# Eleven sorted expert places instead of thirteen, and the first block's rows selected on chip by TensorE

## The chip, the cores and the metric

One core of one Trainium2 chip. The metric is the device time of one execution in microseconds (us), the median of several runs. The kernel before: 1241.75 us (three runs, 1241.37 to 1243.92).

## What is computed

A decoder trunk of two layers over 512 tokens of width 1024. Layer 0 mixes the tokens by a Mamba-2 scan, layer 1 by sparse attention; behind each mixer stands a mixture of experts (MoE), which is what the change is in. Cut to it:

```python
def hierarchical_moe(h, w_group, b_group, w_expert, b_expert, w1, w3, w2):
    t = h.reshape(-1, d)
    g_prob = jax.nn.softmax(t @ w_group + b_group)
    g_val, g_idx = lax.top_k(g_prob, 1)                      # one group of four
    e_logits = (t @ w_expert + b_expert).reshape(-1, 4, 4)
    in_group = jnp.take_along_axis(e_logits, g_idx[:, :, None], axis=1)[:, 0]
    e_val, e_idx = lax.top_k(in_group, 2)                    # two of its four experts
    e_w = jax.nn.softmax(e_val, axis=-1) * g_val
    ...
    hid = silu(einsum('td,edf->tef', t, w1)) * einsum('td,edf->tef', t, w3)
    out = einsum('tef,efd->td', hid * combine[..., None], w2)
```

Sixteen experts, each with w1 and w3 (1024x256) and w2 (256x1024), all in float32, 1.05 MB each. 512 tokens with two experts each make 1024 rows per layer.

## The kernel before

**Blocks and places.** The chosen rows of each layer are sorted by expert into blocks of 128 rows. A place is a fixed run of rows in them, for one expert: `FIRST_ROWS` and `ITEM_ROWS` (L60, L62) give their sizes, `LOAD_AT` their first rows, and `SIDES[b]` (L72) lists which places lie in block b. There are `LOADS` = 19 places per layer and `RUNS` = 11 blocks. The first six places belong to experts 0 to 5, whose weights are loaded before the routing is known. The other thirteen ("items") go to experts in the order of how many rows they have left: on VectorE the kernel sorts the experts by that count, and item n takes the expert of rank `ITEM_RANK[n]`. What fits no place goes to an overflow block, of which up to 14 can run under a condition.

**Weights.** Six cells in SBUF hold an expert each, and place j uses cell `RING[j % 6]`. Cell 4 keeps its w1 and w3 in the tile `xn`, which holds the normed rows before the MoE. SyncE issues all loads in program order (`moe_loads`, L523): the six first experts, then, with the expert numbers read from the sorted table, each item's w1 and w3 as soon as TensorE has done the up product of the last block that uses the cell's former weights (`LAST_BLOCK`, semaphore `pe_h`), and its w2 after the down product (`pe_o`), in the order that `W2_AFTER` writes out.

**A block.** GpSimd gathers the block's 128 rows from a copy of the normed rows in HBM by an indirect DMA (L737), TensorE turns them by eight transposes (`turn_rows`, L1141), VectorE writes the first half of the turned columns with scale and shift (`turned`, L2333) and ScalarE the second (L1681). TensorE then makes the up product: for each of the eight parts of the contraction one matmul per side, into the side's own rows of a PSUM bank (`up_part`, L1169). ScalarE and VectorE make the gated hidden rows, TensorE turns them, and the down product (`down`, L1194) has four parts per side. VectorE scales the result and ScalarE stores it to HBM, from where GpSimd gathers each token's two rows at the end; the last block's rows go by a matmul from SBUF instead.

```python
for k in ks:
    for _, s, rows in sides(n):
        last = mm(bank[2 + par][rows, :], xgT[par][:, k, rows], w13[s][:, :, k, :], k, KD)
```

A matmul whose rows are 32, 64 or 128 wide stands in the trace as a tile of 128*32, 128*64 or 128*128, and a float32 matmul as two passes, so as two records. The places of before give the blocks: 4 x 32 rows (block 0), 2 x 64 (block 1), 128 (2 to 4), 4 x 32 (5), 128 (6, 7), 2 x 64 (8 to 10).

**Order of the routing on VectorE** (`moe`, L2216): choice of group and experts; ranks (with TensorE); the slot of each token for the first places (`row_of`, L2242, which ends with rounding to a block); the choice matrices from which TensorE makes the row indices of blocks 0 and 1 (`row_choice`, L2250); the indices, which release the first two gathers; the sort of the experts (L2268 to L2288); the expert weights of the router (`choice_weights`); the columns of block 0; the slots and choice matrices of the items (`item_places`); the indices of all other blocks; hidden of block 0; columns of block 1. TensorE meanwhile runs matmuls of no use (`busy`, L1100) in some of its waits, and `item_rows` (the items' index matmuls) between the sixth and the seventh part of block 0's up product. ScalarE waits for the first indices, then does columns of block 0, two exponentials, the tanh of block 0 and the columns of block 1.

Of the kernel before, what the change touches and what calls it, by code (L numbers as in the profile page):

```python
# [20 lines left out]
ALU = mybir.AluOpType  # L21
# [3 lines left out]
P = 128  # L25
D = 1024
# [33 lines left out]
FIRST_ROWS = (32,) * 4 + (64,) * 2  # L60
ITEM_RANK = (0, 1, 10, 11, 12, 2, 3, 4, 5, 6, 7, 8, 9)
ITEM_ROWS = (256, 160) + (32,) * 3 + (128,) * 2 + (64,) * 6  # L62
# [7 lines left out]
W2_AFTER = (2, 4, 5, 5, 5, 6, 8, 10, 10, 12, 12, 12, 12)  # L70
RING = (0, 1, 2, 5, 3, 4)
# [4 lines left out]
assert FIRST_ROWS == (32,) * 4 + (64,) * 2 and ITEM_RANK == (0, 1, 10, 11, 12, 2, 3, 4, 5, 6, 7, 8, 9)  # L76
assert LOAD_AT[FIRST] == FIRST_RUNS * P and LOAD_AT[LOADS] == RUNS * P and sorted(ITEM_RANK) == list(range(ITEMS))
# [13 lines left out]
    "xn_stored": 16 * NT, "rt_in": 80, "pe_rt": 1, "d_g": 1, "d_e": 1, "a_r": 2, "d_m": 2, "pe_rank": 1, "d_r": 4 * NT,  # L91
# [31 lines left out]
def build(nc, t):  # L123
    with ExitStack() as ctx:
# [62 lines left out]
        def normed_columns(i):  # L187

            return late_hT if i == 3 else hT

# [129 lines left out]
        R2 = yo[0].rearrange("p (n r) -> p n r", n=8)  # L320
        Bm, Bm2 = mv(8, FIRST_RUNS), mv(8, NB - FIRST_RUNS)
# [14 lines left out]
        pick = [slot[1][:, c * 512:(c + 1) * 512] for c in range(2)]  # L336
# [95 lines left out]
        def _(sp):  # L432
# [83 lines left out]
            load_expert(0, 2, 2)  # L516
            load_w2(0, 2, 2)
            for e in range(2):
                sp.wait_ge(sem("pe_wo"), 3 + e)
                load_expert(0, e, e)  # L520
                load_w2(0, e, e)

            def moe_loads(l):  # L523
                if l == 0:
                    load_up(0, 3, 5, 1)
                    load_w2(0, 3, 5)
                    store_rows(0, 0)
                    store_rows(0, 1)
                    sp.wait_ge(sem("pe_wo"), CT // 2 - 2 + NT)
                    load_up(0, 3, 5, 0)  # L530
                    load_w2(0, 4, 3)
                    store_rows(0, 2)
                    store_rows(0, 3)
                    sp.wait_ge(sem("xn_stored.0"), count("xn_stored.0", 16 * NT))
                    sp.wait_ge(sem("pe_rt.0"), count("pe_rt.0", 1))
                    load_expert(0, 4, 3)
                    sp.wait_ge(sem("n_tr.1"), count("n_tr.1", KD))
                    load_expert(0, 5, 4)
                    load_w2(0, 5, 4)
                else:  # L540
                    sp.wait_ge(sem("pe_pv"), 8)
                    load_up(1, 3, 5, 0)
                    for tt in range(3):
                        store_rows(1, tt)
                    sp.wait_ge(sem("pe_xo"), 2 * NT)
                    load_expert(1, 2, 2)
                    load_up(1, 3, 5, 1)
                    load_w2(1, 2, 2)
                    store_rows(1, 3)
                    load_w2(1, 3, 5)  # L550
                    load_w2(1, 4, 3)
                    sp.wait_ge(sem("xn_stored.1"), count("xn_stored.1", 16 * NT))
                    sp.wait_ge(sem("n_tr.3"), count("n_tr.3", KD))
                    sp.wait_ge(sem("gath1_0"), 16)
                    load_expert(1, 5, 4)
                    load_w2(1, 5, 4)
# [49 lines left out]
            for e in range(2):  # L606
                load_expert(1, e, e)
                load_w2(1, e, e)
            load_expert(1, 4, 3)
# [10 lines left out]
        def _(pool):  # L620
# [111 lines left out]
            def moe(l):  # L732
# [11 lines left out]
                for b in range(RUNS):  # L744
                    if b == FIRST_RUNS:
                        pool.wait_ge(sem(f"d_idx.{l}"), count(f"d_idx.{l}", 2))
                    gather(b)
# [33 lines left out]
        def _(pe):  # L781
# [323 lines left out]
            def moe(l):  # L1105
# [22 lines left out]
                busy(1)  # L1128
# [3 lines left out]
                last.then_inc(sem(f"pe_idx.{l}"), 1)  # L1132

# [7 lines left out]
                def turn_rows(b):  # L1141

                    par = b % 2
                    pe.wait_ge(sem(f"gath{l}_{par}"), 16 * (b // 2) + 16)
                    for hh in range(2):
                        if due(b):
                            pe.wait_ge(sem(f"t_ev{hh}.{l}"), count(f"t_ev{hh}.{l}", b))
                        for k in range(4):
                            kk_ = hh * 4 + k
                            last = pe.transpose(bank[hh][:, k * P:(k + 1) * P], xg[par][:, kk_:D:KD], ident[:])  # L1150
                        last.then_inc(sem(f"pe_t.{l}"), 1)
# [54 lines left out]
                busy(4)  # L1206
                pe.wait_ge(sem(f"d_idx.{l}"), count(f"d_idx.{l}", 1))
                if l == 0:
                    pe.wait_ge(sem("a_late.0"), count("a_late.0", 1))
                turn_rows(0)  # L1210
                busy(2)
                up_begin(0, 6)
                item_rows()
                up_part(0, range(6, KD)).then_inc(sem(f"pe_h.{l}"), 1)
                turn_rows(1)
# [254 lines left out]
        def _(act):  # L1470
# [184 lines left out]
            def moe(l):  # L1655
# [25 lines left out]
                def turned(b):  # L1681
# [5 lines left out]
                    for k in range(4):  # L1687
                        act.activation(xgT[par][:, 4 + k, :], bank[1][:, k * P:(k + 1) * P], ACT.Identity,  # L1688
# [21 lines left out]
                act.wait_ge(sem(f"d_idx.{l}"), count(f"d_idx.{l}", 1))  # L1710
                turned(0)
                act.wait_ge(sem(f"d_g.{l}"), count(f"d_g.{l}", 1))
# [3 lines left out]
                gate_tanh(0)  # L1716
                turned(1)
# [133 lines left out]
        def _(dve):  # L1851
# [308 lines left out]
            def routing_constants():  # L2160
# [4 lines left out]
                dve.memset(less_first[:, 0:4], -32.0)  # L2165
                dve.memset(less_first[:, 4:6], -64.0)
                dve.tensor_scalar(first_at[:, 0:4], iota[:, 0:4], 32.0, None, ALU.mult)
                dve.tensor_scalar(first_at[:, 4:6], iota[:, 0:2], 64.0, float(P), ALU.mult, ALU.add)
                dve.tensor_copy(item_rank[:, 0:2], iota[:, 0:2])
                dve.tensor_copy(item_rank[:, 2:5], iota[:, 10:13])  # L2170
                dve.tensor_copy(item_rank[:, 5:13], iota[:, 2:10])
                dve.tensor_copy(item_rank[:, 13:], iota[:, 13:NE])
# [43 lines left out]
            def moe(l):  # L2216
# [25 lines left out]
                def row_of():  # L2242

                    tt_(picked, M, past.unsqueeze(1).broadcast_to([P, 2, NT, NE]), ALU.mult)
                    red(slf, picked, ALU.add)
                    ts_(nearest, slf, -0.5 * (P - 1), TO_BLOCK, ALU.add, ALU.add)
# [3 lines left out]
                def row_choice(into, chosen, first_block, many):  # L2250
# [10 lines left out]
                row_of()  # L2261
                row_choice(R, Bm, 0, FIRST_RUNS)
                dve.memset(xg[1], 0.0)
                dve.wait_ge(sem(f"pe_idx.{l}"), count(f"pe_idx.{l}", 1))
                dve.tensor_scalar(idx[:, 0:FIRST_RUNS], bank[5][:, 384:384 + FIRST_RUNS], float(SEQ), None, ALU.add)
                dve.drain().then_inc(sem(f"d_idx.{l}"), 1)

                stt(key, tot, float(NE), keybase, ALU.mult, ALU.add)  # L2268
                dve.drain()
                tt_(at_rank, rep(key, NE), bc(key, NE), ALU.is_gt)  # L2270
                red(order, at_rank, ALU.add)
                tt_(at_rank, bc(order, NE), rep(item_rank, NE), ALU.is_equal)
                tt_(perm_rows[0:1], at_rank[0:1].rearrange("p e n -> p n e")[:, 0:ITEMS, :], rep(iota[0:1, 0:NE], ITEMS), ALU.mult)
                red(permf[0:1], perm_rows[0:1], ALU.add)
                dve.tensor_copy(permi[0:1], permf[0:1])
                dve.drain().then_inc(sem(f"over_ids.{l}"), 1)
                tt_(looked, at_rank.unsqueeze(1).broadcast_to([P, 2, NE, NE]),
                    item_table[:].unsqueeze(2).broadcast_to([P, 2, NE, NE]), ALU.mult)
                red(item, looked, ALU.add)
                tt_(over, tot, less_first, ALU.add)  # L2280
                tt_(over, over, item[:, 1], ALU.subtract)
                ts_(over, over, 0.5 * (P - 1), TO_BLOCK, ALU.add, ALU.add)
                ts_(over, over, -TO_BLOCK, 0.0, ALU.add, ALU.max)
                dve.tensor_tensor_scan(base2[:, 1:], ones[:, 0:NE], over, float(RUNS * P), ALU.mult, ALU.add)
                dve.drain()
                tt_(to_item, item[:, 0], first_end, ALU.subtract)
                tt_(to_over, base2[:, 0:NE], item[:, 0], ALU.subtract)
                tt_(to_over, to_over, item[:, 1], ALU.subtract)  # L2288

                def item_places():  # L2290
# [8 lines left out]
                    row_of()  # L2299
                    row_choice(R2, Bm2, FIRST_RUNS, NB - FIRST_RUNS)  # L2300

# [31 lines left out]
                def turned(b):  # L2333
# [4 lines left out]
                    for k in range(4):  # L2338
                        dve.tensor_scalar(xgT[par][:, k, :], bank[0][:, k * P:(k + 1) * P], acol[:, i, k:k + 1],
# [49 lines left out]

                choice_weights()  # L2390
                turned(0)
                item_places()
                item_indices()
                hidden(0)
                turned(1)
# [255 lines left out]
```

## Time and profile before

| | us |
|---|---|
| median of three runs | 1241.75 |
| the profiled execution, its time | 1239.62 |
| its span | 1237.9 |
| first MoE, from the router's logits to the last down product | 577 to 742 |
| second MoE, likewise | 1052 to 1216 |

The profile is one execution on the one core. Times in rows are us from the start of the span unless marked ns. PE is TensorE's matmuls, PEld its weight loads, DVE VectorE, ACT ScalarE, POOL GpSimd, SP SyncE; a q behind a name is the engine's sequencer. PEclk is the share of TensorE's full clock (2.4 GHz) that was granted: 0.50 is 1.2 GHz. L784 is a line of a helper through which most matmuls go, so their tile and stretch tell which they are. What follows `<-` in brackets ended the idle time before the instruction. Ends of matmuls are modelled; their starts are what to read.

### The profile page before, as it was taken

Reading aid. Unit: us, or ns where it says so; the run is one execution under the profiler, and the core shown is the slowest. Engines: PE = TensorE matmul, PEld = TensorE weight load, DVE = VectorE, ACT = ScalarE, POOL = GpSimd, SP = SyncE. Lnnn points to the kernel's source line nnn. Section 1 sums busy time; section 2 is a strip of 40 time slices with the busy share of each in tenths; the row PEclk is TensorE's granted clock in tenths of the full one; section 3 lists DMA queues with packets and bytes.
Section 4 is the critical chain, followed back from the end, with each engine's and each line's share of the span. In section 5 each row is a group of like instructions: output and inputs, shape, how many; then the busy total and the mean of one; then the engine's idle time right before and its main releaser. Section 6 shows DMA issues by size and latency. Waiting matters only on the chain.

```text
span 1237.9 us, 15413 instructions
## 1 busy us (share of the span) xinstructions
PE 1156.8 (93%) x4959; PEld 619.4 (50%) x4959; DVE 665.7 (54%) x1474; ACT 361.7 (29%) x913; POOL 183.9 (15%) x285
## 2 busy tenths in 40 slices
PE   4999999999999999998899979999889999899977
PEld 3565666656666555445344424443554444444422
DVE  2368677676776754437643317138875434743224
ACT  2134444444444422002112114112254542012210
POOL 1012232322323223000100021101110000100002
PEclk9999999999999999999999989999999999999988
DMA  9940985527255172478599969100191004799985
GB/s 324 360 136 19 331 271 196 198 75 262 89 191 211 63 294 113 164 317 341 218 420 422 420 266 326 39 0 1 32 312 65 1 1 163 267 419 422 420 343 200
DMA packets 99549, 269.57 MB, mean 218 GB/s; under 512 B 17517, under 2 KB 50589, under 8 KB 84752
## 3 DMA queue, kind: packets, MB, share of 16 engines
q1 hardware_dynamic: 81088, 233.07, 50.3%
q10 hardware_dynamic: 12912, 19.43, 4.8%
q0 software_dynamic: 5472, 16.14, 3.7%
q8 instruction: 37, 0.61, 0.2%
q14 instruction: 40, 0.33, 0.1%
HBM read 255.56 MB, written 24.71 MB: 226 GB/s over the span
## 4 chain that ended last, share of the span: by engine, by line
PE 64%; issue 12%; DVE 9%; DMA 7%; DVEq 3%; ACT 2%; POOL 1%; SPq 1%; POOLq 0%; ACTq 0%
PE bank L784 51%; DMA wts<-in_moe_w 5%; PE bank L959 2%; DVE work L1866 2%; DMA work<-in_ada_w 1%; PE bank L1263 1%; DVE wts L1866 1%; POOL work L774 1%; PE bank L1150 1%; PE bank L1398 1%; PE bank L1385 1%; DVE work L1855 1%; PE bank L967 1%; DVEq L1881 1%; ACT work L1473 1%
## 5 line engine op out<-in xcount | busy, mean ns | idle before, releaser
L784 PE MATMUL bank<-wts 128*128 128x512 f32 (+1 forms) x1312 | 456.3, 500 | 0.7 <-DVE work L1866 0.5
L784 PE MATMUL bank<-wts,work 128*128 128x512 f32 (+2 forms) x1088 | 381.3, 599 | 8.0 <-DVEq L2341 4.7
L784 PEld LDWEIGHTS bank<-wts 128*128 128x128 f32 x1312 | 244.4, 190 | 176.0 <-issue 159.9
L784 PEld LDWEIGHTS bank<-wts,work 128*128 128x128 f32 (+2 forms) x1088 | 141.2, 158 | 183.3 <-issue 170.9
L784 PE MATMUL bank<-work 128*64 128x512 f32 (+4 forms) x368 | 132.0, 551 | 15.8 <-DMA wts<-in_moe_w 10.3
L1473 ACT ACTIVATE work<-bank 128x512 f32<-128x512 f32 (+2 forms) x123 | 65.1, 547 | 189.3 <-PE bank L784 114.2
L1866 DVE SCALAR_TENSOR_TENSOR work<-work 128x512 f32<-128x512 f32 (+5 forms) x125 | 94.6, 758 | 27.5 <-ACT work L1770 19.2
L1866 DVE SCALAR_TENSOR_TENSOR work<-work,bank 128x256 f32<-128x256 f32 x54 | 22.6, 419 | 127.3 <-ACT work L1697 106.3
L1866 DVE SCALAR_TENSOR_TENSOR wts<-wts,cond 128x1024 f32<-128x1024 f32 x68 | 87.9, 1292 | 4.1
L784 PEld LDWEIGHTS bank<-work 128*64 128x64 f32 (+2 forms) x368 | 42.7, 148 | 61.8 <-issue 52.1
L1697 ACT ACTIVATE work<-bank 128x256 f32<-128x256 f32 x22 | 8.5, 384 | 212.3 <-PE bank L784 212.3
L741 POOL DMA_INDIRECT work<-xn_rows,work x22 | 22.2, 1010 | 211.3 <-PE bank L1150 149.6
L705 POOL TENSOR_TENSOR work<-work 128x256 f32<-128x256 f32 x32 | 27.8, 868 | 170.1 <-DVE work L2109 126.6
L2358 DVE TENSOR_TENSOR work<-bank,work 128x512 f32<-128x512 f32 x22 | 15.2, 692 | 66.2 <-PE bank L784 66.0
L666 POOL TENSOR_TENSOR rstd<-ssq,expo 128x1 f32<-128x1 f32 x16 | 10.4, 653 | 254.3 <-ACT ssq L1483 254.3
L1688 ACT ACTIVATE work<-bank,modcol,acol 128x128 f32<-128x128 f32 x88 | 33.1, 457 | 49.7 <-PE bank L1150 49.7
L784 PE MATMUL bank<-xn,work 128*64 128x512 f32 (+1 forms) x96 | 42.6, 594 | 2.8 <-DMA wts<-in_moe_w 2.8
L1607 ACT ACTIVATE work<-work 128x128 f32<-128x128 f32 x128 | 40.4, 387 | 1.2 <-DMA work<-running_sums 1.2
L1479 ACT ACTIVATE xn<-x_res 128x1024 f32<-128x1024 f32 x16 | 16.8, 1051 | 81.6 <-DVE x_res L2158 65.2
L1817 ACT ACTIVATE xn<-xn,work 128x128 f32<-128x128 f32 (+3 forms) x64 | 35.1, 550 | 19.1 <-DVE work L2573 19.1
L1629 ACT ACTIVATE work<-work 128x256 f32<-128x256 f32 x32 | 13.3, 417 | 90.0 <-POOL work L707 90.0
L2569 DVE CUSTOM_DVE_ANT_0 xn<-bank,work 128x128 f32<-128x128 f32 (+3 forms) x64 | 27.6, 487 | 22.0 <-PE bank L1398 18.0
(267 smaller groups left out, 1313.4 us busy)
## 6 DMA issues: line engine op xcount, KB each, us to landing
wts<-in_moe_w SPq DMA_DIRECT2D x78, 1024.0 KB, 19.0
wts<-in_ada_w SPq DMA_DIRECT2D x10, 4096.0 KB, 13.4
work<-in_moe_w SPq DMA_DIRECT2D x24, 1024.0 KB, 23.5
wts<-in_ssd_w_in SPq DMA_DIRECT2D x15, 1024.0 KB, 10.5
xn<-in_moe_w SPq DMA_DIRECT2D x12, 1024.0 KB, 23.7
slot_rows<-work ACTq DMA_DIRECT2D x20, 512.0 KB, 8.1
wts<-in_ssd_w_in SPq DMA_DIRECT2D x16, 512.0 KB, 12.0
work<-running_sums ACTq DMA_DIRECT2D x32, 256.0 KB, 3.7
```

The costliest lines, as they stand in the source:

```text
L705: pool.tensor_tensor(yb, yb, skip, ALU.add)
L741: pool.indirect_dma_start(xg[b % 2], None, xn_dram[l], bass.IndirectOffsetOnAxis(ap=idx[:, b:b + 1], axis=0), bounds_check=SEQ - 1, oob_is ...
L784: return pe.matmul(out, lhsT, rhs, start=(k == 0), stop=(k == n - 1))
L959: last = pe.matmul(bank[6][:, h * HD:(h + 1) * HD], wmat[:, h, :], xdt[:, h * HD:(h + 1) * HD], start=True, stop=True)
L1473: return act.activation(out, in_, ACT.Copy)
L1479: act.activation(xn[:, tt], x[:, tt], ACT.Square, accum_out=ssq[:, i, tt:tt + 1])
L1607: act.activation(sums[j % 2][:, h, :], sums[j % 2][:, h, :], ACT.Relu, bias=gacs[par][:, j, h:h + 1], scale=-1.0)
L1688: act.activation(xgT[par][:, 4 + k, :], bank[1][:, k * P:(k + 1) * P], ACT.Identity, bias=modcol[:, 3 * i, 4 + k:5 + k], scale=acol[:, i, ...
L1817: act.activation(Sm[u % 2][:, i, 0:w], Sm[u % 2][:, i, 0:w], ACT.Exp, bias=nmx[:, kv, i:i + 1], accum_out=rsum[:, tt % 2, 4 * kv + i:4 * k ...
L1866: return dve.scalar_tensor_tensor(out=out, in0=a, scalar=s, in1=b, op0=op0, op1=op1)
L2358: dve.tensor_tensor(yo[par][:, 0:512], bank[6][:], gatebc[:, 0:512], ALU.mult)
L2569: dve.tensor_tensor_reduce(out=Sm[u % 2][:, i, 0:w], in0=bank[i][:, 0:w], in1=sel[:, tt, 0:w], scale=HD ** -0.5, scalar=-3e38, op0=ALU.add ...
```

## The change

`FIRST_ROWS` becomes four places of 64 and two of 32 rows, for the experts 1, 2, 3, 4, 0, 5 (`FIRST_EXPERT`); eleven items follow instead of thirteen, so 17 loads per layer instead of 19, in eleven blocks as before. The blocks are then 2 x 64 (0 and 1), 32 + 32 + 64 (2), 128 (3, 4, 5), 32 + 32 + 64 (6), 128 (7, 8), 2 x 64 (9, 10). Two of the first places now lie in block 2, beside the first item.

Block 0 is no longer gathered. VectorE writes 0/1 matrices `chosen_rows` (which token stands in which slot) as soon as the slots are known, before they are rounded, and TensorE multiplies the normed rows in `xn` by them, 32 matmuls with the rows as weights, which gives the turned rows at once. Block 1's turn goes to banks 3 and 4. The indices, the sort and the expert weights of the router move behind the columns of block 0, `choice_weights` behind hidden of block 0; `busy` goes in three places. SyncE's load of the sixth first expert into `xn` waits for the selection (`pe_t`).

```diff
-FIRST_ROWS = (32,) * 4 + (64,) * 2
-ITEM_RANK = (0, 1, 10, 11, 12, 2, 3, 4, 5, 6, 7, 8, 9)
-ITEM_ROWS = (256, 160) + (32,) * 3 + (128,) * 2 + (64,) * 6
+FIRST_ROWS = (64,) * 4 + (32,) * 2
+FIRST_EXPERT = (1, 2, 3, 4, 0, 5)
+ITEM_RANK = (4, 0, 1, 10, 5, 2, 3, 6, 7, 8, 9)
+ITEM_ROWS = (64, 256, 160, 32, 64) + (128,) * 2 + (64,) * 4
...
-W2_AFTER = (2, 4, 5, 5, 5, 6, 8, 10, 10, 12, 12, 12, 12)
-RING = (0, 1, 2, 5, 3, 4)
+W2_AFTER = (2, 2, 4, 5, 5, 6, 8, 10, 10, 10, 10)
+RING = (0, 1, 5, 2, 3, 4)
...
+        def rows_banks(b):
+
+            return (bank[3], bank[4]) if b == 1 else (bank[0], bank[1])
...
+        chosen_rows = yo[1][:, 512:].rearrange("p (t r) -> p t r", t=NT)
...
-        pick = [slot[1][:, c * 512:(c + 1) * 512] for c in range(2)]
+        pick = [slot[0][:, c * 512:(c + 1) * 512] for c in range(2)]
...
                     sp.wait_ge(sem("n_tr.1"), count("n_tr.1", KD))
-                    load_expert(0, 5, 4)
-                    load_w2(0, 5, 4)
+                    sp.wait_ge(sem("pe_t.0"), count("pe_t.0", 2))
+                    load_expert(0, FIRST_EXPERT[5], 4)
+                    load_w2(0, FIRST_EXPERT[5], 4)
...
-                    sp.wait_ge(sem("gath1_0"), 16)
-                    load_expert(1, 5, 4)
-                    load_w2(1, 5, 4)
+                    sp.wait_ge(sem("pe_t.1"), count("pe_t.1", 2))
+                    load_expert(1, FIRST_EXPERT[5], 4)
+                    load_w2(1, FIRST_EXPERT[5], 4)
...
-                for b in range(RUNS):
+                for b in range(1, RUNS):
...
-                busy(1)
+                def select_rows(hh):
+
+                    for tt in range(NT):
+                        pe.wait_ge(sem(f"d_sel.{l}"), count(f"d_sel.{l}", tt + 1))
+                        for k in range(4):
+                            last = pe.matmul(bank[hh][:, k * P:(k + 1) * P], xn[:, tt, hh * 4 + k:D:KD], chosen_rows[:, tt, :],
+                                             start=(tt == 0 and k == 0), stop=(tt == NT - 1 and k == 3))
+                    last.then_inc(sem(f"pe_t.{l}"), 1)
+
...
+                select_rows(0)
                 for n in range(2 * NT):
                     pe.wait_ge(sem(f"d_r.{l}"), count(f"d_r.{l}", n + 1))
                     last = mm(bank[5][:, 384:384 + FIRST_RUNS], R[:, n, :], Bm[:, n, :], n, 2 * NT)
                 last.then_inc(sem(f"pe_idx.{l}"), 1)
+                select_rows(1)
...
-                busy(4)
-                pe.wait_ge(sem(f"d_idx.{l}"), count(f"d_idx.{l}", 1))
-                if l == 0:
-                    pe.wait_ge(sem("a_late.0"), count("a_late.0", 1))
-                turn_rows(0)
-                busy(2)
-                up_begin(0, 6)
+                pe.wait_ge(sem(f"t_ev0.{l}"), count(f"t_ev0.{l}", 1))
+                for j, s, _ in sides(0):
+                    pe.wait_ge(sem(f"exp13_{s}.{l}"), count(f"exp13_{s}.{l}", 32 * (j // 6) + 32))
+                up_part(0, range(4))
+                pe.wait_ge(sem(f"t_ev1.{l}"), count(f"t_ev1.{l}", 1))
+                up_part(0, range(4, 6))
+                turn_rows(1)
+                up_part(0, range(6, KD)).then_inc(sem(f"pe_h.{l}"), 1)
                 item_rows()
-                up_part(0, range(6, KD)).then_inc(sem(f"pe_h.{l}"), 1)
-                turn_rows(1)
...
-                act.wait_ge(sem(f"d_idx.{l}"), count(f"d_idx.{l}", 1))
                 turned(0)
+                turned(1)
+                gate_tanh(0)
...
                 row_of()
+                for tt in range(NT):
+                    dve.tensor_scalar(chosen_rows[:, tt, :], iota[:], slf[:, 0, tt:tt + 1], None, ALU.is_equal)
+                dve.drain()
+                for tt in range(NT):
+                    stt(chosen_rows[:, tt, :], iota[:], slf[:, 1, tt:tt + 1], chosen_rows[:, tt, :], ALU.is_equal, ALU.add
+                        ).then_inc(sem(f"d_sel.{l}"), 1)
+                block_of()
                 row_choice(R, Bm, 0, FIRST_RUNS)
                 dve.memset(xg[1], 0.0)
...
+                turned(0)
                 dve.wait_ge(sem(f"pe_idx.{l}"), count(f"pe_idx.{l}", 1))
                 dve.tensor_scalar(idx[:, 0:FIRST_RUNS], bank[5][:, 384:384 + FIRST_RUNS], float(SEQ), None, ALU.add)
                 dve.drain().then_inc(sem(f"d_idx.{l}"), 1)
...
-                choice_weights()
-                turned(0)
                 item_places()
+                turned(1)
                 item_indices()
                 hidden(0)
-                turned(1)
+                choice_weights()
                 gate(i, (6, 7), gatebc)
                 overflow_ids()
```

`block_of` is the rounding that stood at the end of `row_of`.

## Rows read from the trace of the kernel before

**Rows 1.** The page, part 1: busy time, share of the span, instructions.

```profile
PE 1156.8 (93%) x4959; PEld 619.4 (50%) x4959; DVE 665.7 (54%) x1474; ACT 361.7 (29%) x913; POOL 183.9 (15%) x285
```

**Rows 2.** Chain of waits, first MoE: start us, us, what.

```profile
585.03 2.14 DVE work L2256 x8
...
589.27 5.84 DMA work<-xn_rows,work
...
598.13 9.15 PE bank L784 x80
...
609.99 7.09 PE bank L784 x32
...
618.41 10.63 PE bank L784 x48
...
641.93 10.30 PE bank L784 x24
...
693.43 30.47 DMA wts<-in_moe_w
...
724.03 11.56 PE bank L784 x44
```

**Rows 3.** Chain of waits, second MoE.

```profile
1059.87 2.14 DVE work L2256 x8
...
1084.20 7.09 PE bank L784 x32
...
1167.63 30.41 DMA wts<-in_moe_w
...
1198.17 11.73 PE bank L784 x44
```

**Rows 4.** Windows: stretch, length, PE PEld DVE ACT POOL busy, PEclk, DMA share, GB/s.

```profile
587.60:592.00 4.40, 4.40 (x8) 1.86 (x8) 3.72 (x10) 0.00 (x0) 2.27 (x2) 0.61 1.01 423
...
595.20:607.20 12.00, 11.93 (x93) 5.64 (x93) 6.82 (x29) 1.81 (x6) 0.80 (x1) 1.00 0.01 1
...
617.00:718.00 101.00, 99.35 (x442) 44.18 (x441) 37.60 (x97) 20.62 (x56) 6.94 (x7) 1.00 1.02 421
718.00:724.00 6.00, 1.08 (x4) 0.20 (x4) 0.00 (x0) 0.17 (x1) 0.00 (x0) 0.76 0.96 398
```

**Rows 5.** Timeline of PE, last work before block 10 in both MoEs.

```profile
715.75 0.60 PE L1227 MATMUL bank<-ident,wts 128*128 128x128 f32 x4
...
1189.97 0.60 PE L1227 MATMUL bank<-ident,wts 128*128 128x128 f32 x4
```

**Rows 6.** Timeline of DVE, the routing of the first MoE.

```profile
584.03 0.17 DVE L1862 TENSOR_SCALAR work<-work 128x8 f32<-128x8 f32 x1
...
588.38 0.17 DVE L1866 SCALAR_TENSOR_TENSOR work<-bank,work 128x16 f32<-128x16 f32 x1
...
595.30 0.18 DVE L2326 TENSOR_TENSOR work<-work 128x16 f32<-128x16 f32 x1
...
596.16 1.36 DVE L2339 TENSOR_SCALAR work<-bank,acol,modcol 128x128 f32<-128x128 f32 x4
...
600.88 2.14 DVE L2256 TENSOR_SCALAR work<-iota,work,tokid 128x128 f32<-128x128 f32 x8
```

**Rows 7.** Timeline of PEld, weight loads of the items' index matmuls.

```profile
603.41 1.86 PEld L784 LDWEIGHTS bank<-work 128*128 128x128 f32 x16 [0.84 <-DVE work L2256]
```

**Rows 8.** Timeline of POOL, gather of block 2; the line's landing times, all 22.

```profile
606.40 0.98 POOL L741 DMA_INDIRECT work<-xn_rows,work  x1 [14.55 <-DVEq L2306]
...
DMA to landing us min/median/max: 4.0/9.0/10.7
```

**Rows 9.** Timeline of PE and PEld, two starts of an up product.

```profile
621.37 0.60 PE L784 MATMUL bank<-wts,work 128*32 128x512 f32 x3
...
621.91 0.30 PEld L784 LDWEIGHTS bank<-wts,work 128*128 128x128 f32 x2 [0.84 <-issue]
...
641.66 0.30 PEld L784 LDWEIGHTS bank<-wts,work 128*128 128x128 f32 x2
```

## What I predict, blind

> **What bounds the kernel now.** The page's first part comes first: TensorE is busy for 93% of the span [rows 1], so a gain must come from time in which it waits or is slow, and a loss from anything that makes it slower. The chain of waits then shows where it waits. In the first MoE it leaves TensorE twice [rows 2]. At the front, VectorE writes the eight row choices at 585.03, the first gather runs from 589.27 for 5.84 us, block 0 starts at 598.13 and block 1 at 609.99. At the back, a weight transfer of 30.47 us ends the wait before the last block at 724.03. The second MoE repeats both, 474 us later [rows 3]. The windows say why the back is late [rows 4]: from 617 to 718 us the DMA engines run at a share of 1.02 and move 421 GB/s while TensorE is busy as well; in the next 6 us TensorE has 1.08 us of work and DMA still 0.96. So blocks 1 to 9 go at TensorE's pace, and block 10 at the pace of the weights.
>
> **The change, part by part.**
>
> *Two expert loads fewer per layer.* A layer streams 13 experts after block 0, the change 11. An expert is three transfers of 1.05 MB, so 6.3 MB go, 14.9 us at 421 GB/s. How much TensorE was held up: its last work before block 10 ends at 715.75 + 0.60 = 716.35 [rows 5]. What follows to 735.59 is twelve steps over the contraction (one of up, four of down of block 9, seven of up). Twelve undisturbed steps take 10.30 us (at 641.93 [rows 2]), so they could end at 726.7: 8.9 us are lost. In layer 1, 1189.97 + 0.60 + 10.3 = 1200.9 against 1209.90: 9.0. Since 14.9 is more than 8.9, TensorE sets the pace to the end: **17.9 us** saved, with some 6 us per layer of spare transfer time. The stores and gathers behind block 9 hang on its down product and move with it.
>
> *Rows of block 0 by TensorE, the sort behind.* Counted on VectorE from 584.03 [rows 6], where a slot's rounding starts. New ahead of it: eight 128x128 instructions, at 2.14/8 = 0.27 us as the eight of [rows 2]; the second four also add, which I put at 0.29; with drains 2.3 us. The rounding, the choices and the memset then end at 588.3 + 2.3 = 590.6. The columns of block 0 take 1.4 [rows 6] and now stand ahead of the indices: these come at 592.3 instead of 588.3. The sort takes 588.38 to 595.30 = 6.9, so 599.2; the item places, from 597.6 to 600.88 + 2.14, take 5.4, so 604.6; the columns of block 1 another 1.4: block 1 can start at **606.0**, not 609.99. The expert weights of the router, 0.9 us, leave this path, and stand behind the hidden of block 0, where VectorE has time.
>
> On TensorE: 32 selecting matmuls, each with a weight load of 128x128. Sixteen such loads, two to a matmul, took 1.86 [rows 7], so a matmul takes 0.23 and each half of the selection 3.7 us. First half 585.5 to 589.2, index matmuls to 589.9, second half to 593.6, block 0's eight steps of 0.86 with the turn of block 1 (0.9) to 601.4, item indices when VectorE has them, 604.8. That is inside the 606.0. If the clock falls in the selection as it does from 587.6 to 592.0 (0.61 granted [rows 4]), the halves take up to twice as long, and 604.6 covers about 3 us of that: no cost, at worst 2 us per layer. The gather of block 1 is issued at 593; unloaded it lands 4 to 6 us later, loaded 9 [rows 8], which gives 597 to 602, and pushes block 1 by 1 us at the worst. SyncE's load of the sixth first expert now waits for the selection, since it overwrites the rows read there: it moves to 594, into a stretch in which DMA moved 1 GB/s [rows 4], and is used in block 2 only.
>
> What is late next is the gather of block 2. Its index follows the columns of block 1, and 0.9 us pass from index to issue, as from 588.38 to 589.27 [rows 6, 2]: 607.0, where 606.40 stood before [rows 8]. Before, it had until 617; now TensorE wants its rows at 606.0 + 6.9 + 0.4 = 613.3. The weight loads are released at 601.4, ahead of it, so I take the loaded 9.0 [rows 8]: 616.0, a stall of 2.7 us, during which down of block 0 waits too. Of the 4.0 us, 1.3 stay; in layer 1, where the front is 0.6 us shorter now [rows 2, 3], about 0.3. **1.6 us** in all; between 0 and 7 with the gather's ends.
>
> *New row places.* The widths matter most. Before, every block has sides of one width: 4x32, 2x64 or 128. Now blocks 2 and 6 hold 32, 32 and 64 rows, and each step over the contraction goes from 32-wide tiles to a 64-wide one and back. No block of the trace does that, so I bound it. Lower end: the three sides run side by side as equal ones do, two passes of 10.30/24 = 0.43, so 0.86 us a step [rows 2]: nothing. Upper end: a change of width is a barrier. What the trace shows of such a change is 32 to 128: the last pass of the old width starts at 621.37, the first of the new one 0.54 later, not 0.43, and its weight load starts only there, at 621.91; without a change the load starts at 641.66, ahead of the end of the turn at 641.93 [rows 9, 2]. So the old width runs out before the new one is even loaded. By the chain, the twelve steps with two changes take 10.63, those with none 10.30 [rows 2]: 0.11 to 0.17 a change. I take the barrier, since 32 to 128 is the nearest row and its load could well have gone ahead, and 0.11. A step is then 0.43 + 0.54 + 0.43 + 0.54 = 1.94, 1.08 more; eight up and four down steps make 13.0 us per block, 25.9 per layer, **51.8 us** in all (57.6 at 0.17). Nothing covers it: TensorE carries the path, and the weights, earlier than before, wait for it.
>
> The Trainium skill, TensorEngine Tiling (Array Packing), Key Properties under Tiling Modes, states that changing the tiling mode, not just the tile, drains TensorE; by that rule the sum holds the 51.8 us, and without it, it would hold none. The trace agrees as far as 32 to 128 goes: 0.11 us and a late weight load.
>
> **Sum.** -17.9 - 1.6 + 51.8 = +32.3 us. The profiled execution took 1239.62 us, of which 1237.9 is span; the median of the runs is 1241.75, 2.1 above. On the median: **1274**.
>
> **Rivals.**
> - *Widths overlap.* Against my forecast: what a tile needs is its own columns; four equal tiles do run side by side, and 32, 32 and 64 don't touch; the barrier seen may belong to full width alone, whose load needs all columns free. For it: the late load of [rows 9], which had free time of 0.43 us. Then the 51.8 go, and 1241.75 - 19.5 = **1222.3**; 1217 if the gather of block 2 lands as unloaded ones do, 1227 if the selection runs at the low clock. The point is well under a barrier's price: the change is no gain once a mixed step costs 0.41 us more (19.5 us / 48 steps).
>   The Trainium skill, TensorE: Matmul & The Clock Gate, Part 3, puts a tile's place into masks of each instruction and lets tiles in different groups overlap; by that the time is this rival's.
> - *The weights stay last.* Loads now wait for block 6, and the last two experts' transfers after it could still end block 10's wait. Against it: 6 us to spare per layer, above. With overlapping widths and the whole 17.9 lost: 1240.
> - *Not what it says: places too small.* 22 gathers stand for eleven blocks in each of two layers, so no overflow block ran before. Counting the reference's router choices on the given inputs, the tightest new places hold 62 of 64 and 31 of 32 rows; a flipped choice could make an overflow block, whose load is on the path: some 15 us each, 1290 or 1238.
>
> **How the numbers follow.** Barrier 0.57, overlap 0.37, weights last 0.03, overflow 0.03. The barrier's own range: changes of width at 0.11 to 0.17 us, the front from 7 us better to 4 us worse (both selections at the low clock), give 1268 to 1284. For 8 in 10 the range must reach into the overlap: 1216 to 1284. A difference of 0.2%, 2.5 us, is about what runs of this kernel can tell from none. Slower 0.59 (barrier, most of overflow), same 0.03 (weights last), faster 0.38.
>
> **What would show it.** Right: blocks 2 and 6 take about 15.5 us for up where others take 6.9, with 64-wide passes starting 0.5 after the 32-wide ones; block 1 starts some 4 us earlier after the choice of experts, block 2's turn waits for its gather; block 10 starts with no wait for weights. Wrong: 64- and 32-wide passes that start together, or a wait for weights ahead of block 10. A front no shorter than before would mean that the selection, not VectorE, sets block 1.

## The result, and the profile after

The changed kernel takes **1291.58 us** (median of 4 runs, 1289.32 to 1293.14) against 1241.74 (1241.37 to 1243.92): a ratio of 1.0396, 95% interval 1.0376 to 1.0416, which is 49 us more. The forecast was 1274 and the range ended at 1284: the sign and the main mechanism came out, but one term of the sum was wrong by some 15 us. The profiled execution took 1291.14 us with a span of 1289.4. TensorE is busier still, by 68 us against [rows 1]:

```profile
PE 1224.6 (95%) x4947; PEld 649.9 (50%) x4947; DVE 669.8 (52%) x1498; ACT 362.1 (28%) x913; POOL 182.2 (14%) x285
```

The chain of waits of the first MoE, to be laid beside [rows 2] (start us, us, what):

```profile
586.50 7.84 PE bank L1141 x32
...
596.03 7.74 PE bank L1141 x32
...
610.15 3.78 PE bank L792 x24
...
614.96 9.11 DMA work<-xn_rows,work
...
625.27 21.16 PE bank L792 x64
...
647.76 10.65 PE bank L792 x32
...
659.52 15.00 PE bank L792 x40
...
687.08 19.32 PE bank L792 x56
...
719.15 15.00 PE bank L792 x40
```

The transfer of 30.47 us that ended the wait before block 10 is gone. L1141 is the selection: two halves of 7.8 us. The gather that ends last is now that of block 2. Where pieces of 10.3 to 10.65 us stood for twelve steps, some of 15.0 and 19.3 stand among them: the up and the down products of blocks 2 and 6, which hold sides of two widths and are called mixed below. The second MoE, beside [rows 3], has the same:

```profile
1088.07 7.85 PE bank L1141 x32
...
1117.23 8.42 DMA work<-xn_rows,work
...
1126.84 19.46 PE bank L792 x64
...
1159.40 15.00 PE bank L792 x40
```

The windows (columns as in [rows 4]) show that the back has turned round. TensorE is busy in all of the 103.60 us, and DMA, at a share of 1.02 there before, has room:

```profile
646.40:750.00 103.60, 103.60 (x345) 40.51 (x345) 30.46 (x81) 17.65 (x48) 5.94 (x6) 1.00 0.72 290
```

Inside a mixed block, the timeline of TensorE (one step of block 2 in the second MoE; records of one kind are drawn together, so the third record of the `x3` already is the other 32-wide side's first pass of the next step):

```profile
1130.36 0.62 PE L792 MATMUL bank<-xn,work 128*32 128x512 f32 x1
1130.81 0.59 PE L792 MATMUL bank<-wts,work 128*32 128x512 f32 x1
...
1131.34 1.62 PE L792 MATMUL bank<-wts,work 128*64 128x512 f32 x3
1132.35 0.62 PE L792 MATMUL bank<-xn,work 128*32 128x512 f32 x1
```

From one 32-wide start to the next, 1130.36 to 1132.35, a step takes 1.99 us. The two 32-wide sides share their passes; the 64-wide side starts only when they are through, and its weights are loaded only then, as [rows 9] had it for 32 to 128:

```profile
1131.34 0.19 PEld L792 LDWEIGHTS bank<-wts,work 128*64 128x64 f32 x2 [0.84 <-issue]
```

Four mixed pieces against uniform ones (10.63 and 10.30 in [rows 2], 10.45 in the chain of e1 below) cost, in the second MoE, (19.46 - 10.63) + (15.00 - 10.30) + (19.32 - 10.45) + (15.00 - 10.30) = 27.1 us, so 54.2 us in two layers.

The selecting line itself, by its durations (ns, min/median/max):

```profile
L1141 PEld LDWEIGHTS bank<-work,xn x128: 312/336/338, 586.5 to 1105.5; 128*128 128x128 f32 x128
L1141 PE MATMUL bank<-work,xn x128: 339/442/576, 586.5 to 1105.6; 128*128 128x128 f32 x128
```

A half is 16 matmuls of two passes each; 7.84 / 32 = 0.245 us a pass, 0.49 a matmul. The forecast had 0.23 a matmul. What follows from it stands in three rows of the timeline, of VectorE, TensorE and VectorE again:

```profile
606.15 2.14 DVE L2284 TENSOR_SCALAR work<-iota,work,tokid 128x128 f32<-128x128 f32 x8
...
611.95 2.54 PE L792 MATMUL bank<-work 128*128 128x23 f32 x17
...
613.95 0.18 DVE L2315 TENSOR_SCALAR work<-bank 128x23 int32<-128x23 f32 x1 [2.84 <-PE bank L792]
```

VectorE has the item choices at 608.3, but TensorE comes to them only at 611.95, so the indices are made at 613.95 after a wait for TensorE. In the forecast VectorE was the one that others wait for.

### The profile page after: what moved, and what is told of

It reads as the page before. It is cut to its first block, busy times and chain, and to the rows that moved or that the text cites. A ratio compares the mean times of both kernels' runs of the same rounds, so it can differ in the third digit from the quotient of the medians.

```text
span 1289.4 us, 15352 instructions
## 1 busy us (share of the span) xinstructions
PE 1224.6 (95%) x4947; PEld 649.9 (50%) x4947; DVE 669.8 (52%) x1498; ACT 362.1 (28%) x913; POOL 182.2 (14%) x285
## 4 chain that ended last, share of the span: by engine, by line
PE 72%; issue 11%; DVE 8%; DMA 3%; DVEq 3%; ACT 2%; POOL 1%; SPq 0%; ACTq 0%; POOLq 0%
PE bank L792 56%; PE bank L1141 2%; PE bank L967 2%; DVE work L1886 1%; PE bank L1172 1%; DMA work<-xn_rows,work 1%; DMA work<-in_ada_w 1%; PE bank L1284 1%; DVE wts L1886 1%; POOL work L782 1%; PE bank L1406 1%; PE bank L1419 1%; PE bank L975 1%; ACT work L1494 1%; PE bank L1432 1%
## 5 line engine op out<-in xcount | busy, mean ns | idle before, releaser
L792 PE MATMUL bank<-wts,work 128*128 128x512 f32 (+2 forms) x992 | 411.2, 603 | 5.3 <-DVE work L1957 2.4
L792 PEld LDWEIGHTS bank<-wts,work 128*128 128x128 f32 (+2 forms) x992 | 136.1, 162 | 216.2 <-issue 206.3
L792 PE MATMUL bank<-work 128*64 128x512 f32 (+4 forms) x400 | 146.6, 546 | 0.3 <-ACT work L1494 0.3
L792 PEld LDWEIGHTS bank<-work 128*64 128x64 f32 (+2 forms) x400 | 48.1, 157 | 63.4 <-issue 62.3
L2349 DVE TENSOR_SCALAR work<-bank,acol,modcol 128x128 f32<-128x128 f32 x88 | 30.0, 403 | 13.3 <-PE bank L1172 7.0
## 6 DMA issues: line engine op xcount, KB each, us to landing
wts<-in_ada_w SPq DMA_DIRECT2D x10, 4096.0 KB, 13.5
wts<-in_ssd_w_in SPq DMA_DIRECT2D x15, 1024.0 KB, 10.7
```

What stands on the lines that cost most here:

```text
L792: return pe.matmul(out, lhsT, rhs, start=(k == 0), stop=(k == n - 1))
L2349: dve.tensor_scalar(xgT[par][:, k, :], rows_banks(b)[0][:, k * P:(k + 1) * P], acol[:, i, k:k + 1], modcol[:, 3 * i, k:k + 1], ALU.mult, A ...
```

## The experiments

All eleven kernels compute the whole reference. Each ratio is to runs of the kernel before that were taken beside it, and the last column is the ratio less 1, times 1241.7 us.

| run | median us | ratio to before (95%) | us |
|---|---|---|---|
| the change | 1291.58 | 1.0396 (1.0376 to 1.0416) | +49.2 |
| e1_uniform | 1239.10 | 0.9987 (0.9968 to 1.0005) | -1.6 |
| e2_widths_apart | 1283.31 | 1.0335 (1.0306 to 1.0365) | +41.6 |
| e8_back_and_forth | 1287.28 | 1.0367 (1.0324 to 1.0410) | +45.6 |
| e3_contiguous | 1282.12 | 1.0319 (1.0289 to 1.0350) | +39.6 |
| e5_uniform_gathered | 1225.26 | 0.9861 (0.9836 to 0.9886) | -17.3 |
| e6_uniform_contiguous | 1229.85 | 0.9907 (0.9888 to 0.9926) | -11.5 |
| e7_index_earlier | 1240.88 | 0.9999 (0.9985 to 1.0013) | -0.1 |
| e9_kept_busy | 1231.91 | 0.9926 (0.9900 to 0.9952) | -9.2 |
| e10_contiguous_busy | 1225.52 | 0.9883 (0.9862 to 0.9904) | -14.5 |
| e11_strided_busy | 1237.45 | 0.9975 (0.9962 to 0.9989) | -3.1 |
| e4_gathered_first | 1276.79 | 1.0300 (1.0275 to 1.0324) | +37.3 |

### Is it the mixed widths? (e1_uniform)

```diff
-ITEM_RANK = (4, 0, 1, 10, 5, 2, 3, 6, 7, 8, 9)
-ITEM_ROWS = (64, 256, 160, 32, 64) + (128,) * 2 + (64,) * 4
+ITEM_RANK = (10, 1, 0, 4, 5, 2, 3, 6, 7, 8, 9)
+ITEM_ROWS = (32, 160, 256, 64, 64) + (128,) * 2 + (64,) * 4
...
```

> The eleven sorted places are laid out in another order (32, 160, 256, 64, 64, 128, 128 and four of 64 rows), so that every block holds sides of one width only; the selection on chip and everything else stay as in the changed kernel. Theory A (sides of different widths in one block exclude each other, and each step of such a block costs 1.98 us and not 0.86): the 12 steps of each of four blocks fall back, about 48 x 1.12 = 54 us are gone, 1291.6 becomes about 1237, and the blocks on the chain read 10.3 and 15.0 us in pairs without the 15.0 and 19.3 us pieces of before. Rival C (the mixed blocks are slow because of their transfers or buffers, or the loss sits elsewhere in the eleven places): 1280 to 1292.

Measured: 1.0396 falls to 0.9987, 50.8 us less. Its chain of waits, from block 2 on:

```profile
624.97 10.59 PE bank L792 x80
...
648.65 10.63 PE bank L792 x48
...
671.84 10.45 PE bank L792 x40
```

No piece of the blocks is longer than 10.7 us. Theory A stands, rival C falls: same rows, same loads, another order, and the loss of the mixed blocks is gone.

### What a step of 1.98 us is made of (e2_widths_apart, e8_back_and_forth)

```diff
 # e2: in a mixed block, all steps of one width, then all of the other
-for k in ks:
-    for _, s, rows in sides(n):
+for group in groups:
+    for k in ks:
+        for _, s, rows in group:
...
```

The down product is changed likewise, in e2 and in e8.

> The places stay mixed; in a mixed block each product now does all its 32-wide parts first and then all its 64-wide parts, so that the width changes once in a run of steps and not twice in each step. Nothing is left out. Theory A: the two widths still run one after the other, and only the price of the changes goes: a step falls from 1.985 to 2 x 0.86 = 1.72 us, 48 x 0.265 = 12.7 us less one change for each run of steps (some 12 x 0.13 = 1.6): about 1280.5. Rival D (the step is slow because each instruction waits for its own weights, not because of the changes): no difference, 1289 to 1293.

```diff
 # e8: every second step of a mixed block in reverse order
-    for _, s, rows in sides(n):
+    for _, s, rows in sides(n)[::-1 if mixed(n) and k % 2 else 1]:
...
```

> The places stay mixed; in a mixed block every second step does its sides in reverse order (32, 32, 64, then 64, 32, 32), so that the width changes once a step and not twice, and each 64-wide side still stands beside 32-wide ones. Nothing is left out. Theory A (exclusion: 1.72 us a step, and 0.13 us for each change): a step of 1.85 us, 48 x 0.13 = 6.3 us less: about 1285. Rival B (the widths could overlap, and each change costs (1.985 - 0.86) / 2 = 0.56 us by itself): a step of 1.42 us, 27 us less: about 1264.5.

Two pieces of the chain of e2, second MoE, and the same two of e8:

```profile
1120.54 17.59 PE bank L792 x64
...
1151.24 14.20 PE bank L792 x40
```

```profile
1127.15 18.52 PE bank L792 x64
...
1158.78 14.59 PE bank L792 x40
```

Against 19.46 and 15.00 of the change, e2 saves 1.87 and 0.80 us, e8 0.94 and 0.41. Twice over (two such blocks a layer), in two layers, that makes 10.7 and 5.4 us, near the 11.1 and 6.3 expected of theory A. The timeline of e8 has its step directly, two steps from a pair of 32-wide passes to the next:

```profile
634.18 0.62 PE L792 MATMUL bank<-xn,work 128*32 128x512 f32 x1
...
637.88 0.62 PE L792 MATMUL bank<-xn,work 128*32 128x512 f32 x1
```

(637.88 - 634.18) / 2 = 1.85 us, as expected under A; rival B asked for 1.42. Half the changes take away half of 0.26, not half of 1.12. This is the run that parts the two: in e2 the widths stand one after the other anyhow. Rival D falls too, since e2 alters nothing but the order. The medians moved by 7.6 (e2) and 3.6 us (e8), with intervals of 4 to 5 us either way, so the sizes are read from the rows. A mixed step is then 0.86 + 0.86 for two widths one after the other, and 2 x 0.13 for the changes.

The Trainium skill, TensorEngine Tiling (Array Packing), Key Properties under Tiling Modes, says that a change of mode, not of tile, drains TensorE. The rows agree: one width starts only when the other has run out, and each change costs 0.13 us. The Trainium skill, TensorE: Matmul & The Clock Gate, Part 3, lets tiles of separate groups overlap: here that held for sides of one width, 0.86 us for two 64s or four 32s, and not for 32 beside 64.

### Why the selection is slow (e3_contiguous)

```diff
-pe.matmul(bank[hh][...], xn[:, tt, hh * 4 + k:D:KD], chosen_rows[:, tt, :],
+pe.matmul(bank[hh][...], xn[:, tt, (hh * 4 + k) * P:(hh * 4 + k + 1) * P], chosen_rows[:, tt, :],
...
-pe.transpose(banks[hh][...], xg[par][:, kk_:D:KD], ident[:])
+pe.transpose(banks[hh][...], xg[par][:, kk_ * P:(kk_ + 1) * P], ident[:])
...
+if i % 2 == 1:
+    out, rows = out.rearrange("p (k q) -> p k q", k=KD), rows.rearrange("p (q k) -> p k q", k=KD)
```

> The normed rows of the two expert layers are written by the normalisation with the eight column groups one behind the other, so that the 128 x 128 weights of each selecting matmul and of each turn of gathered rows are contiguous instead of every eighth element. Nothing is left out. Theory S (the weight load with a step of 8 elements, 0.335 us against 0.19 us elsewhere, sets the pace of 0.245 us a pass): the halves of the selection fall from 7.8 to about 3.7 us, block 1 starts about 8 us earlier in each layer, and the gather of block 2 with it: 14 to 16 us less, 1276 to 1278. Rival F (a full-precision 128 x 128 by 128 x 128 product takes 0.49 us whatever its step): halves of 7.8 us, 1290 to 1293; a slower normalisation (0.75 us a tile now) would show as a few us more.

Measured: 9.6 us less by the ratios, not 14 to 16. The selecting line and the chain:

```profile
L1141 PEld LDWEIGHTS bank<-work,xn x128: 192/192/338, 588.1 to 1095.4; 128*128 128x128 f32 x128
L1141 PE MATMUL bank<-work,xn x128: 275/275/553, 588.1 to 1095.5; 128*128 128x128 f32 x128
```

```profile
588.12 6.75 PE bank L1141 x32
...
596.55 3.68 PE bank L1141 x32
```

The weight load falls from 0.336 to 0.192 us, and the second half takes 3.68 us, the very 3.7 of the forecast. Theory S stands, rival F falls. The first half does not follow, 6.75 us and in the second MoE 6.15: this stretch runs mostly at 1.2 GHz, as the window says (PEclk 0.55):

```profile
588.10:594.90 6.80, 6.78 (x35) 6.80 (x35) 4.32 (x16) 0.00 (x0) 0.00 (x0) 0.55 0.01 2
```

The two first halves together are 5.5 us longer than 3.7 each, which is about what the 9.6 us lack of the 14 to 16. The edit also moves the step of eight elements into the normalisation on VectorE, whose tiles ahead of the MoE take 1.15 to 1.18 us instead of 0.75; how much of that is on the path is not shown.

The Trainium skill, Advanced Engine Details and Errata, SBUF Cachelines, puts the memory's lines at 16 bytes and a penalty on accesses that go to another line each; the selection's weights step by eight f32 elements, 32 bytes, and the load's 0.336 against 0.192 us agrees.

### The front by itself (e5_uniform_gathered, e4_gathered_first)

Both take the diff's front back: `turn_rows(0)` for `select_rows`, gathers from block 0 on, the sort ahead, `busy(1)`, `busy(4)`, `busy(2)` in place. e5 does so with the uniform places, e4 with the change's own.

> Eleven places in the order of one width for each block, and the front of the kernel before: block 0 is gathered, the sort stands ahead of it, the filler products are back, and no selection is made. Against the run with uniform blocks (1239.1) it differs by the front alone. Theory A + front (mixing cost 52 us, the new front costs 12 to 15 us against the old one, two loads fewer give 17.9 us): 1241.5 - 17.9 = 1223.6, with 1 us of more routing work 1222 to 1226. Rival (the new front costs nothing, and the two loads give little because something else ends last): 1236 to 1241.

> The eleven places in the changed kernel's own order, with the two blocks of mixed widths in each layer, and the front of the kernel before in place of the selection. Nothing is left out. Theory (the terms add up: 1241.5 - 17.9 for the two loads + 52.5 for the mixed widths): about 1276, which is 15 us under the changed kernel. Rival (the earlier start of block 1 is lost in the mixed blocks, whose weights or rows come late): 1284 to 1292.

Measured: e5 is 17.3 us under the kernel before, the fastest of all by its ratio. Uniform places with the new front lie 15.6 us above it, and in the mixed order the new front costs 49.2 - 37.3 = 11.9. The widths cost 50.8 with the new front, 37.3 + 17.3 = 54.6 with the old. The terms add up; both rivals fall. In e5 nothing waits for weights ahead of block 10, but ahead of block 2 TensorE does, for 0.34 us in the first MoE and 1.94 in the second.

### Putting the new front right (e6, e7, e9, e10, e11)

e6 is e1 with the edit of e3.

> Uniform blocks and the column groups one behind the other for the selection, together; nothing is left out. If the two losses add up: 1239.1 - 9.5 = 1229.6 (1227 to 1232). If the earlier front only makes the weights bind again, so that the gain is lost at the tail: 1236 to 1240.

Measured 1229.85: the gains add up, with 9.9 us for the step of the weights. e7 goes on from there:

```diff
 up_part(0, range(4, 6))
+item_rows()
 turn_rows(1)
 up_part(0, range(6, KD)).then_inc(sem(f"pe_h.{l}"), 1)
-item_rows()
...
 item_places()
+item_indices()
 turned(1)
-item_indices()
```

> As the run before it in this call (uniform, contiguous), and the indices of the later blocks are made before block 1 is turned, on TensorE and VectorE, so that the gather of block 2 goes out 1.3 us earlier in the second layer and up to 3 us in the first. Theory (the gather of block 2 ends last of what block 1 waits for, with 2.8 us of stall in the first layer): 2.5 to 5 us less, about 1226. Rival (the turn of block 1, which is now later, ends last in its place): no change, 1229 to 1231.

Measured 1240.88, **11 us worse**, which neither theory had. The chain of e7:

```profile
605.39 2.20 PE bank L792 x16
607.59 0.92 PE bank L1172 x8
608.50 1.89 PE bank L792 x8
...
612.89 14.49 DMA wts<-in_moe_w
...
627.52 9.85 PE bank L792 x64
```

and that of e6 at the same place:

```profile
608.64 9.53 DMA work<-xn_rows,work
618.21 1.97 PE bank L1172 x8
620.18 12.39 PE bank L792 x80
```

`item_rows` waits for VectorE's choices until 605.39, and the last two steps of block 0's up product stand behind it. Their end frees the buffer into which the weights for block 2 go (SyncE waits for `pe_h`): 610.4, where it was 605.4 in e6. SyncE issues the transfer at 610.57 instead of 605.58, and the weights come at 612.89 + 14.49 = 627.4. The gather went out earlier, as meant: block 2's turn, at 617.52, waits for nothing. But the gather no longer ends last. Ahead of block 2's up product TensorE is idle for 5.38 and 6.93 us in the two MoEs, where e6 waits 3.09 and 1.97 for the gather. That the second of the two ends is near was to be seen in e6: with the 17.0 us that e7 shows from the release to the last weights, they would come at some 622.4 there, an estimate, 3 us before the up product of block 2 starts at 625.5.

Three filler products in the gap ahead of the first half:

```diff
+busy(3)
 select_rows(0)
```

on e7 (e9), on e6 (e10), and on e1 with its strided weights (e11):

> As the one before, and three filler products stand in the 2.8 us gap ahead of the first half of the selection, where TensorE waits for VectorE; they were in the kernel before and the change took them out. Theory (the first half takes 6.2 to 6.8 us and not 3.7, since it runs at a granted clock of 0.55 after that gap): both first halves fall to 3.7 us, 2.5 to 5 us less in all, about 1222. Rival (the clock falls for another reason, or VectorE's index work sets the end): within 1 us of the one before.

> As the uniform, contiguous run (1229.85), with the three filler products ahead of the first half and with the indices of the later blocks left in their old place. Theory (the first half is slow by the clock after the gap, and block 0 also frees its weights' buffers earlier): both first halves 3.7 us and not 6.2 to 6.8, some 2.5 us less in each layer, about 1224.5. Rival (VectorE's choice of rows or the weights of block 2 end last whatever TensorE does): 1228 to 1231.

> As the uniform run (1239.1), with the strided selection of the changed kernel, and the three filler products ahead of its first half. Theory S (with a step of 8 elements the weight load sets the pace of 0.245 us a pass at either level of the clock): both halves stay at 7.7 us, and the time at 1238 to 1240. Rival (the strided halves too are slow by the clock): first halves of 4 to 6 us, 1230 to 1235.

The timeline of TensorE in e10, then in e11:

```profile
584.77 2.82 PE L1111 MATMUL bank<-ones,ident 128*128 128x512 f32 x6
587.66 3.84 PE L1141 MATMUL bank<-work,xn 128*128 128x128 f32 x32
...
593.04 3.82 PE L1141 MATMUL bank<-work,xn 128*128 128x128 f32 x32
```

```profile
586.99 7.88 PE L1141 MATMUL bank<-work,xn 128*128 128x128 f32 x32
```

The window of e11 over its first half, and that of the change over its own:

```profile
586.00:594.00 8.00, 7.93 (x33) 7.11 (x31) 5.29 (x20) 0.00 (x0) 0.00 (x0) 1.00 0.02 8
```

```profile
586.50:594.30 7.80, 7.80 (x34) 7.80 (x35) 4.30 (x16) 0.00 (x0) 0.00 (x0) 0.78 0.01 2
```

With contiguous weights and the clock held, both halves take 3.8 us. With strided weights a half takes 7.88 us although 2.4 GHz is granted throughout; in the change the halves took 7.74 to 7.85 at means of 0.66 to 0.78. There the strided weights set the pace at either level, as theory S said, and e11 lies only 1.5 us under e1, with intervals that overlap. e9 gains 9.1 us over e7, nearly twice the 5 expected at most; its two first halves account for 5.0 of them. e10 gains 3.0 over e6, where the intervals overlap: what the fillers give back in time is not settled. What lowers the clock stays open as well. In the profiled execution of e6 the first half took 3.81 us in the first MoE and 6.18 in the second, each right after a wait of 2.83 us; the windows over the two halves:

```profile
588.00:591.70 3.70, 3.69 (x34) 3.70 (x34) 3.40 (x15) 0.00 (x0) 0.00 (x0) 1.00 0.02 4
1055.70:1061.90 6.20, 6.20 (x35) 6.20 (x35) 4.30 (x16) 0.00 (x0) 0.00 (x0) 0.60 0.42 178
```

2.4 GHz all through in the one, mostly 1.2 GHz in the other: the wait by itself does not decide it. e10 and e5 can't be told apart (1225.5 and 1225.3 us); both beat the two kernels given. So of the 15.6 us that the new front cost, the contiguous weights give back 9.9 and the fillers some 3.0, and what is left, 2.8, lies within the intervals. That the new front is faster than the old one, as the forecast had it, no run shows.

## Why the prediction missed

- **Two expert loads fewer** (-17.9): right. e5, which is that with uniform widths and the old front, gains 17.3 us (14.2 to 20.4), and block 10 waits for no weights there, nor in the profile after.
- **New row places** (+51.8): right, and near in size: 50.8 and 54.6 us from two pairs of runs. The step was 1.98 to 1.99 us for 1.94 forecast, since a change costs 0.13 and not 0.11; and the late weight load from which the forecast took its barrier stands in each mixed step.
- **Rows of block 0 by TensorE** (-1.6, 0 to 7 better, up to 4 worse): **this is the step that failed**, at "a matmul takes 0.23 and each half of the selection 3.7 us". It took 0.49 and 7.8, and the front cost 12 to 16 us more than the old one. The 0.23 came from [rows 7], loads of contiguous weights, put to weights with a step of eight elements. e3 brought the 3.7 us back by contiguous weights alone, in the half that ran at 2.4 GHz. (The forecast's own rows would also have given 4.0 - 0.6 - 2.7 = 0.7 us for layer 1, not 0.3; that doesn't bear on the miss.)
- From there it goes on as the forecast's own arithmetic would have it: two halves of 4.1 us more put TensorE 8 us later, so "inside the 606.0" no longer holds, and the item indices wait for TensorE. Counted from where VectorE has the slots, block 1's up product starts 2.9 us later than before in the first MoE (585.04 to 613.85, against 584.03 to 609.99) and 4.2 later in the second, not 4 us earlier. The prediction had named this sign: a front no shorter would mean that the selection, not VectorE, sets block 1. The landing of the gather was right (9.0 forecast, 9.11), with a start 8 us later. That the stall behind it agrees too (2.7 forecast, 2.74 and 2.04) is partly luck: in the forecast VectorE set both its ends, here TensorE's index matmuls do, right ahead of block 1. Behind that stall, the piece with up of block 2 took 21.16 us in the first MoE and 19.46 in the second, a further 1.7 us (granted clock 0.62 from 626 to 630 us). Together, 2.9 + 4.2 + 2.7 + 2.0 + 1.7 = 13.5 us, which is within the 12 to 16.
- **The low clock** was put at no cost while VectorE covers it. Here too the cover was gone. In the change itself it still cost nothing that the runs can tell, since the strided weights set the pace (e11); with contiguous weights the first half at the low clock still took 6.2 to 6.8 us. The fillers that the change takes out had no term of their own.
- **The rivals.** Overlapping widths: refuted by the timeline, in which the 64-wide side starts 0.53 us after the last 32-wide pass, by e1 and by e8. Weights last before block 10: no such wait; before block 2 it appeared in e7 and e9, and for a short time in e5. Places too small: the profile after has 20 gathers for ten gathered blocks in two layers, so no overflow block ran.
- **The range** ended at 1284, since the front's bad end allowed only for the clock. (Its own worst terms, 57.6 for the widths and 4 for the front, add up to 1285.5; the time lies above that too.) The trace of before had a warning row. By shapes, its weight loads for turns of gathered rows, which have the same step (line L1150), take longer than those of turns with contiguous weights (L1398):

```profile
L1150 PEld LDWEIGHTS bank<-ident,work 128*128 128x128 f32 x176 | 21.6, 194 | 6.1 <-issue 6.1
L1398 PEld LDWEIGHTS bank<-ident,xn 128*128 128x128 f32 x160 | 17.1, 140 | 13.3 <-ACT work L1473 4.9 <-issue 4.3 <-ACT xn L1817 3.6
```

Read as a factor of 194 / 140 = 1.4, it would have put the halves at 5.1 us. That is still short of 7.8, but it would have opened the range on the side on which the time lay.

## What to carry to other kernels

Blocks that share TensorE among sides of several widths should hold one width each: here a mere reordering of the places was worth 51 us, more than the whole of the saved transfers. A price for a matmul taken from another row holds only if the operand's step is the same too; 32 bytes between elements doubled this one. Before a wait is shortened, look at what else ends near it: pulling the index forward held back the release of a buffer and cost 11 us.

## What was not expected of the hardware

- A weight load of 128x128 f32 took 0.336 us with a step of eight elements and 0.192 without (selection), 0.193 and 0.141 in the turns of gathered rows (medians, the change and e3); for the selection that doubles the pass, 0.245 against 0.115 us (3.68 / 32), and the strided pass does not shorten when the granted clock rises from 0.78 to 1.00 (halves of 7.84 and 7.88 us).
- Two widths side by side exclude each other (1.72 us a step for 0.86) and cost 0.13 us a change.
- The same wait of 2.83 us ahead of the selection was followed by a granted clock of 1.00 in one MoE and of 0.60 in the other of the same execution.
